# The last adds of a norm's sum of squares moved from VectorE into the mean's matmuls

### Which function is being tuned?

```python
def rms_norm(x, g):
    xf = x.astype(jnp.float32)
    y = xf * lax.rsqrt(jnp.mean(xf * xf, axis=-1, keepdims=True) + NORM_EPS)
    return (y * g.astype(jnp.float32)).astype(x.dtype)
...
def swiglu(h, w1, w3, w2):
    return (jax.nn.silu(h @ w1) * (h @ w3)) @ w2
...
    for l in range(DEPTH):
        g = norm_gains[l]
        x = x + 0.5 * rms_norm(swiglu(rms_norm(x, g[0]), ffn_w1[l, 0], ffn_w3[l, 0], ffn_w2[l, 0]), g[1])
        hn = rms_norm(x, g[2])
        ...
        x = x + rms_norm(mix, g[3])
        x = x + 0.5 * rms_norm(swiglu(rms_norm(x, g[4]), ffn_w1[l, 1], ffn_w3[l, 1], ffn_w2[l, 1]), g[5])
```

### What was edited?

The tree over the residual's squares ends one level earlier, at two tiles, and the pre-norm's mean takes both as operands that accumulate. `add_tail` is gone: the mean of a block's result takes `sumsq` and each of the two (feed-forward) or four (output projection) last squared tiles. The waits and counts follow. In `quad` the second half's spread of the post-norm moves from behind k-step 7 of the first pair to behind k-step 1 of the second; the pre-norm's mean moves from k-step 0 to 2 of the second pair, and its spread from 4 to 6. On VectorE one weight split moves ahead of the pre-norm's diagonal.

```diff
--- before.py
+++ after.py
@@ -81,12 +81,11 @@
     TAIL = [TAIL_FFN if n in POST_FFN else TAIL_WO if n in POST_WO else () for n in range(14)]
     LAST = [len(tail) for tail in TAIL]
 
-
-    SQUARES, ADDS = [4] * 14, [6] * 14
+    SQUARES, ADDS = [4] * 14, [4] * 14
     SQUARES[N_CKV], SQUARES[N_CQ] = KK, KQ
     ADDS[N_CKV], ADDS[N_CQ] = KK - 1, KQ - 1
     for n in POST_FFN + POST_WO:
-        SQUARES[n], ADDS[n] = KD - LAST[n], KD - LAST[n] - 1 + 2 * (LAST[n] - 1)
+        SQUARES[n], ADDS[n] = KD - LAST[n], KD - LAST[n] - 1
 
     SQ0 = [sum(SQUARES[:i]) for i in range(15)]
     A0 = [sum(ADDS[:i]) for i in range(15)]
@@ -578,7 +577,7 @@
             def x_update(t, n, g_post, u, gcol, n_pre):
 
                 last = LAST[n] - 1
-                act.wait_ge(sumsq_added, A0[n] + SQUARES[n] - 1)
+                act.wait_ge(sumsq_added, A0[n + 1])
                 for i in range(LAST[n]):
                     tail_square(n, u, 0, i)
                     tail_y(n, 0, i, g_post)
@@ -858,7 +857,7 @@
             split(U0[6] + 4)
             split(U0[6] + 5)
             ffn(6, N_F3, gain(1, 5, 0))
-            act.wait_ge(sumsq_added, A0[N_F3] + SQUARES[N_F3] - 1)
+            act.wait_ge(sumsq_added, A0[N_F3 + 1])
             for e in range(2):
                 for i in range(LAST[N_F3]):
                     tail_square(N_F3, NU, e, i)
@@ -942,20 +941,11 @@
                 v.tensor_tensor(xT[:, a:b, half(e)], xT[:, a:b, half(e)], y[:, a:b, half(e)], ALU.add
                                 ).then_inc(x_ready, 1)
 
-            def add_tail(n, e):
-
-                for i in range(LAST[n] - 1):
-                    dve.wait_ge(sq_last, SQ_LAST0[n] + LAST[n] * e + i + 1)
-                    dve.wait_ge(sumsq_added, A0[n] + SQUARES[n] - 1 + (LAST[n] - 1) * e + i)
-                    v.tensor_tensor(sumsq[:, half(e)], sumsq[:, half(e)], last_square(n, i)[:, half(e)], ALU.add
-                                    ).then_inc(sumsq_added, 1)
-
             def x_update(t, n, factor, gcol, u, r_end):
 
                 def lo(e, m):
                     gated_split(t, KD * e + m, m, gcol, xg, half(e))
 
-                add_tail(n, 0)
                 post_var(n, 0)
                 post_diag(n, 0, factor)
                 split(u)
@@ -968,8 +958,6 @@
                         split(u + 1)
                     x_group(t, n, e, 2, GROUPS, r_end)
                     for m in range(2, KD):
-                        if e == 0 and m == 4:
-                            add_tail(n, 1)
                         if e == 0 and m == 5:
                             post_var(n, 1)
                         lo(e, m)
@@ -982,9 +970,9 @@
 
                 for e in range(2):
                     dve.wait_ge(sq_ready, SQ0[n] + 2 * e + 2)
-                    for step, w in enumerate((KD // 2, KD // 4, KD // 8)):
+                    for step, w in enumerate((KD // 2, KD // 4)):
                         if step:
-                            dve.wait_ge(sumsq_added, A0[n] + 3 * e + step)
+                            dve.wait_ge(sumsq_added, A0[n] + 2 * e + 1)
                         v.tensor_tensor(sqs[:, 0:w, half(e)], sqs[:, 0:w, half(e)], sqs[:, w:2 * w, half(e)],
                                         ALU.add).then_inc(sumsq_added, 1)
 
@@ -992,8 +980,8 @@
 
                 x_squares(n)
                 norm_var(n)
+                split(u + 4)
                 norm_diag(n, 0, 1.0, T[3])
-                split(u + 4)
                 split(u + 5)
 
             def ffn(st, n_post, kv=None):
@@ -1332,13 +1320,11 @@
             norm_factor(N_PRE5)
             ffn(6, N_F3)
             r_end = R0[6] + results[6]
-            add_tail(N_F3, 0)
             post_var(N_F3, 0)
             post_diag(N_F3, 0, 0.5)
             for group in range(len(OUT_GROUPS)):
                 x_group(X_F3, N_F3, 0, group, OUT_GROUPS, r_end)
                 if group == 1:
-                    add_tail(N_F3, 1)
                     post_var(N_F3, 1)
                 if group == 2:
                     post_diag(N_F3, 1, 0.5)
@@ -1374,13 +1360,13 @@
 
             def mean(n, e=0, width=D, cols=range(TS), parts=None):
 
-                pe.wait_ge(sumsq_added, A0[n + 1] - (LAST[n] - 1 if LAST[n] and e == 0 else 0))
+                pe.wait_ge(sumsq_added, A0[n + 1])
                 if LAST[n]:
                     pe.wait_ge(sq_last, SQ_LAST0[n] + LAST[n] * (e + 1))
                 if EV0[n]:
                     pe.wait_ge(r_ready, EV0[n])
                 if parts is None:
-                    parts = [sumsq[:] if width != D else sqs[:, 0]]
+                    parts = [sumsq[:]] if width != D else [sqs[:, 0], sqs[:, 1]]
                 for c in cols:
                     for i, src in enumerate(parts):
                         ins = t.matmul(norm_bank[e][:, c:c + 1], src[:, c * P:(c + 1) * P], mean_w[width][:],
@@ -1394,7 +1380,7 @@
 
             def post_mean(n, e):
                 mean(n, e, D, range(HT * e, HT * (e + 1)),
-                     [sumsq[:], last_square(n, LAST[n] - 1)[:]])
+                     [sumsq[:]] + [last_square(n, i)[:] for i in range(LAST[n])])
 
             def post_spread(n, e):
                 spread(n, e, half(e))
@@ -1426,11 +1412,11 @@
                         first = by_halves and e == 0
                         if first and (p, k) == (0, 1):
                             post_mean(n_post, 1)
-                        if first and (p, k) == (0, UT - 1):
+                        if first and (p, k) == (1, 1):
                             post_spread(n_post, 1)
-                        if not first and (p, k) == (1, 0):
+                        if not first and (p, k) == (1, 2):
                             mean(n_pre)
-                        if not first and (p, k) == (1, 4):
+                        if not first and (p, k) == (1, 6):
                             spread(n_pre)
                     return after
```

### What does the profiler show before the change?

One profiled execution on the slowest core, in us unless ns is written; L12 is line 12 of the kernel. 1 busy time (PEld: TensorE's weight loads), 2 busy tenths in 40 slices (PEclk: granted clock), 3 DMA queues, 4 the chain that ended last, 5 costly groups with the idle time before them and its releaser, 6 DMA issues.

```text
span 1990.5 us, 25639 instructions
## 1 busy us (share of the span) xinstructions
PE 1940.2 (97%) x9871; PEld 1647.2 (83%) x9871; DVE 980.9 (49%) x1431; ACT 701.2 (35%) x1095; POOL 51.5 (3%) x56
## 2 busy tenths in 40 slices
PE   6999999989999999999999999999999999999998
PEld 5888888978889888888988888889777898888887
DVE  5544432467756644442285444334667574444323
ACT  3323222345545323232253232223455452232222
POOL 0000000011100000000000000000000000000000
PEclk9999999999999999999999999999899999999999
DMA  5333333322213233333233333332211223323331
GB/s 160 86 104 94 96 95 97 85 62 85 75 53 96 85 105 89 100 88 108 82 86 93 105 92 97 95 95 81 64 38 54 64 65 105 103 86 103 98 96 43
DMA packets 344628, 174.63 MB, mean 88 GB/s; under 512 B 12158, under 2 KB 344044, under 8 KB 344556
## 3 DMA queue, kind: packets, MB, share of 16 engines
q1 hardware_dynamic: 341728, 171.47, 30.1%
q10 hardware_dynamic: 2828, 2.15, 0.4%
HBM read 171.50 MB, written 2.10 MB: 87 GB/s over the span
## 4 chain that ended last, share of the span: by engine, by line
PE 86%; DVE 8%; ACT 3%; issue 1%; DMA 1%; POOL 0%; SPq 0%; ACTq 0%; DVEq 0%
PE acc L1358 26%; PE acc L1359 25%; PE acc L1360 25%; PE sco L1358 3%; PE sco L1360 2%; PE sco L1359 2%; DVE xg L912 1%; DVE y L935 1%; DVE sqs L988 1%; DVE xT L942 1%; PE acc L1542 1%; DVE wl L877 1%; PE aux L1386 1%; ACT wh L531 1%; DMA raw<-in_ffn_w_dram 1%
## 5 line engine op out<-in xcount | busy, mean ns | idle before, releaser
L1358 PE MATMUL acc<-xg,wh 128*128 128x512 f32 (+1 forms) x1832 | 687.3, 375 | 7.8 <-DVE xg L1261 3.4
L1359 PE MATMUL acc<-xg,wh 128*128 128x512 f32 (+1 forms) x1832 | 680.8, 372 | 0.0
L1360 PE MATMUL acc<-xg,wl 128*128 128x512 f32 (+1 forms) x1832 | 680.6, 371 | 0.0
L877 DVE TENSOR_TENSOR wl<-raw,wh 128x1024 fp32r<-128x1024 f32 (+1 forms) x332 | 385.6, 1188 | 177.8 <-ACT wh L531 171.4
L1358 PEld LDWEIGHTS acc<-xg,wh 128*128 128x128 f32 x1832 | 346.3, 189 | 70.2 <-issue 4.5
L1359 PEld LDWEIGHTS acc<-xg,wh 128*128 128x128 f32 x1832 | 346.1, 189 | 59.8 <-issue 1.7
L1360 PEld LDWEIGHTS acc<-xg,wl 128*128 128x128 f32 x1832 | 346.2, 189 | 59.6
L531 ACT ACTIVATE wh<-raw 128x1024 fp32r<-128x1024 f32 (+1 forms) x332 | 327.0, 1023 | 138.6 <-PE acc L1360 88.5
L1360 PE MATMUL acc<-hT,wl 128*128 128x512 f32 (+1 forms) x704 | 255.2, 362 | 0.0
L1359 PE MATMUL acc<-hT,wh 128*128 128x512 f32 (+1 forms) x704 | 255.2, 362 | 0.0
L1358 PE MATMUL acc<-hT,wh 128*128 128x512 f32 (+1 forms) x704 | 255.2, 362 | 0.0
(11 more groups left out here) (222 smaller groups left out, 1828.9 us busy)
## 6 DMA issues: line engine op xcount, KB each, us to landing
raw<-in_ffn_w_dram SPq DMA_DIRECT2D x240, 512.0 KB, 4.5
raw<-in_ffn_w_dram SPq DMA_DIRECT2D x32, 384.0 KB, 3.4
raw<-in_moba_w_qkv_dram SPq DMA_DIRECT2D x24, 512.0 KB, 3.7
raw<-in_moba_w_o_dram SPq DMA_DIRECT2D x8, 512.0 KB, 3.9
raw<-in_mla_w_o_dram SPq DMA_DIRECT2D x8, 512.0 KB, 4.0
raw<-in_mla_w_dq_dram SPq DMA_DIRECT2D x4, 512.0 KB, 3.7
raw<-in_mla_w_uq_dram SPq DMA_DIRECT2D x8, 256.0 KB, 3.0
raw<-in_w_ukv_dram SPq DMA_DIRECT2D x16, 128.0 KB, 3.0
```

The lines of the kernel that those rows point to most:

```text
L877: v.tensor_tensor(wl[:, slot, 0:tiles], raw[:, slot, 0:tiles], f32(wh[:, slot, 0:tiles]), ALU.subtract).then_inc(w_lo, 1)
L1358: t.matmul(dst, w_h, m_h, start=start, stop=False)
L1359: t.matmul(dst, w_h, m_l, start=False, stop=False)
L1360: return t.matmul(dst, w_l, m_h, start=False, stop=stop)
```

### What were the times without the change?

| | us |
|---|---|
| median of 3 runs | 1992.74 |
| lowest to highest | 1990.84 to 1992.80 |
| the profiled execution | 1992.74 |
| its span | 1990.5 |
| TensorE (PE) busy | 1940.2 (97%) |
| VectorE (DVE) busy | 980.9 (49%) |
| ScalarE (ACT) busy | 701.2 (35%) |
| GpSimd (POOL) busy | 51.5 (3%) |

### Did it help?

Run time went up by 0.66%.

| | before | after |
|---|---|---|
| median, us | 1992.77 | 2005.26 |
| lowest to highest, us | 1990.84 to 1995.10 | 2004.26 to 2007.34 |
| ratio, 95% interval | | 1.0066, 1.0054 to 1.0080 |
| span of the profiled execution, us | 1990.5 | 2001.7 |

The change makes the kernel 12.5 us slower by the medians (0.63%), and 0.66%, 13.2 us, by the ratio, which is taken over 14 runs of the changed kernel (2004.0 to 2009.2). The forecast was 2000.0 us, in 1993.5 to 2005.0: the direction held, and the time lies just above the range.

The account below looks back on a forecast made before the run. TensorE, busy 97% of the span, was taken as the bound; -9.8 + 14.4 + 3.5 + 0.5 = +8.6 us, with some overlap of new waits, gave 2000 us, range 1993.5 to 2005.

Parts of the forecast that it names:

- What bounds the kernel: Whole kernel: TensorE, busy 97% of the span, so the change is worth idle removed minus work and new waits added.
- The removed waits: Seams between blocks: TensorE's stalls for the squares' last adds vanish, 5.2 us at pre-norms and 4.6 at post-norms, -9.8 us.
- The added passes: Mean's matmuls of pre-norms and post-norms: 128 more passes at 0.11 us each, not hidden behind ordinary matmuls, +14.4 us.
- The late pre-norm spread: Last pair, spread two k-steps later: copy and first multiply end about 0.7 us after it, five seams, +3.5 us.
- The late post-norm spread: Second half's post-norm: VectorE delayed 0.8 to 1.7 us, partly given back by the shorter tree; +0.5 us charged.
- overlap: New waits: some should overlap, so the forecast was 2000 us after a sum of +8.6 us.
- The strongest way to the other side: Shorter add chains free the streamed second half, passes cost half, spread's move nothing: near 1990 us, -9.8 + 7.2 us.

### Why the time rose, and why the forecast was too low

**The cause.** The change does two things. One moves the last adds of the squares from VectorE into the mean's matmuls. The other puts the norm's matmuls behind later k-steps (a k-step is one of the eight feature tiles that a product is summed over), so that VectorE gets the norm's factors later and TensorE waits for it at each seam, the change from one block to the next: new waits of 8.8 us in all. Moving the adds into TensorE's matmuls costs a little more than the waits it removes: with the norm's matmuls put back behind their old k-steps and the adds left on TensorE, the kernel took 1996.8 us, 3.2 us above the kernel before in the same session (0.18%, 0.08% to 0.28%). Putting those matmuls behind later k-steps is the larger part, 8.5 us by the medians, 9.6 by the ratios. (The two medians of the kernel before differ by 0.8 us, so 3.2 and 8.5 miss 12.5 by that much.) Alone, with all adds still on VectorE, the later k-steps cost 4.4 us (0.26%, 0.16% to 0.35%). In these two runs the order of one weight split and the pre-norm's diagonal on VectorE went with the k-steps.

**What bounds the kernel** was said rightly: TensorE was busy 97% of the span, so its passes and waits count, and VectorE's work counts where TensorE waits for it. VectorE lost 13.2 us of busy time, and the kernel got slower.

**The removed waits** did vanish. The forecast took them as 9.8 us, from the idle time of the matmuls. By the idle time of the weight loads, which run one matmul ahead, they were 12.3 us (6.7 for the tree's last add, 5.6 for the tail adds), and starts of the matmuls around one of them agree with the larger figure (0.94 us lost; 0.79 by the matmuls and 0.99 by the loads listed). This term was 2.5 us too small, which made the forecast slower than the right figure would have.

**The added passes** were said rightly: 128 more instructions, 0.11 us each also in a row of twenty, 14.4 us. A pass with one moving column takes about as long as an ordinary matmul of 256 columns (0.12 us), and the weight load of both is of 128 columns. The Trainium skill says in "TensorE: Matmul & The Clock Gate", section "Back-to-back issue gap", that in a stream of weight loads and matmuls both set the spacing; the trace agrees, with 0.11 us for one column and 0.12 for 256. Taken with the removed 12.3 us the exchange is +2.1, and the one wait for the tree that is left with the old places, 1.6 us by the loads, makes it +3.7; measured +3.2. Losses of clock (below) differ between the two profiles as well, so the match is closer than the accounting deserves.

**The late pre-norm spread** came out right in its total and not in its places: the forecast gave 0.7 us at each of five seams, 3.5 us. The new waits for the first scaled results are 1.0 us each at two seams to a feed-forward block, 1.1 us more at the block-sparse attention and 0.5 us in the first block, 3.7 together, and none at the two other seams. The forecast left out the weight split that the change puts ahead of the diagonal on VectorE. Beside it GpSimd's step of the norm (the mean to the power -1/2) takes 1.92 us instead of 1.01 at five pre-norms, and TensorE waits 0.2 us for the diagonal at four of them, 0.8 us. What that order costs by itself was not measured.

**The late post-norm spread** is the step that failed. The forecast saw that it would delay VectorE's second half by 0.8 to 1.7 us, and charged 0.5 us in all, as if TensorE had nearly that much slack at every seam. It doesn't: while VectorE updates the second half, TensorE streams its tiles one by one, and now waits 0.9 us for the third of them at each of five seams, 4.3 us. At one seam VectorE stood idle for 3.83 us until the spread came, 0.89 before. It began its second half 5.3 us later on the clock of the profile, 3.7 of which TensorE was behind by then, so 1.6 us later as TensorE sees it. That is within the forecast's 0.8 to 1.7, and 1.6 against a wait of 0.9 leaves an estimated slack of 0.7 us: the delay was right, and the slack was taken as too large. With that spread alone put back, the wait left the list and the kernel took 2002.5 us, 2.7 us less (4 by the ratios). With 4.3 for 0.5 the forecast's sum is 12.4 instead of 8.6 us. That this is near the measured 12.5 is luck: with the removed waits at 12.3 as well it is 9.9. The 1.3 us that the forecast then took off for overlap had no row behind it.

**The granted clock** was not in the forecast. Behind some means of the output projections, 20 passes long, TensorE runs for 3.4 us at 1.2 GHz (a granted clock of 0.58 over 4 us, matmuls 0.21 us apart where they had been 0.12), about 1.5 us lost each time. It came at three of these four means in the full change and at two with the old places, at 9 of 16 in the four profiled kernels whose means are 20 passes in a row. It came at none in the kernel before or with the output projections' adds put back on VectorE, where the time that the two output-projection seams take over the kernel before fell from 6.4 and 4.9 us to 2.1 each. Twenty passes in a row aren't needed for it: with each mean in two bursts of ten the lower clock came at two of the four all the same, and the kernel took 2008.5 us. Nor is a long mean: with the moves alone, eight passes behind a wait of 1.1 us, it came at one of four, and in the kernel before once at the first pre-norm, eight passes behind a wait of 1.2 us. The Trainium skill ("TensorE: Matmul & The Clock Gate", "What's actually happening") calls these two levels the states of a gate that follows how busy TensorE has been; the trace shows the two levels, and the fall behind one-column passes while TensorE's busy share reads 100%.

**The parts together.** Passes 14.4, less the removed waits 12.3, plus the new waits 8.8 (4.3, 3.7 and 0.8), make 10.9 us without the clock. Three stretches of half clock at 1.5 add 4.5. But the profile of the kernel before had 3.4 us of half clock near its start and 10.2 us in the second attention that the changed kernel lacks. From the starts of the same matmuls in the two profiles they are worth an estimated 1.7 and 2.5 us (the second less a wait of 1.6 us that the full clock uncovers). That leaves 11.2 us, and the spans of the two profiled executions differ by 11.2; the parts are not known as closely as that. In all, the changed kernel's profile has no more time at the lower clock than the kernel before, 20.5 us against 23.9 away from the two ends. So the lower clock lengthens two seams and does not make the kernel slower as a whole in these profiles. What decides where it comes stays open, and so does its share in the 12.5 us of the medians, since it was read from one profiled execution of each kernel.

**The strongest way to the other side**, that shorter add chains free the streamed second half, passes cost half and the move of the pre-norm's spread nothing, was wrong in all three: TensorE waited 4.3 us more for the second half, a pass took the full 0.11 us, and the first scaled results cost 3.7 us.

### What carries over to other kernels?

A matmul with one moving column isn't free on a bound TensorE: it pays the weight load of its stationary operand, here 0.11 us, and an add of 0.42 us on an idle VectorE is cheaper than the four passes that replace it wherever no one waits for it. When a small matmul heads a chain on another engine whose result TensorE streams later, putting it a few k-steps later costs at each seam what the stream lacks in slack. Count the slack tile by tile: here the wait came at the third tile of eight. Independent work put into a gap of the chain isn't free either: here it slowed GpSimd's step beside it from 1.01 to 1.92 us. Two changes that remove the same wait don't add up: a later consumer and a shorter producer are worth that wait once.

### What did the runs show of the hardware?

- The granted clock fell to its lower level for 3.4 us behind rows of one-column passes though TensorE's busy share stayed at 100%. It fell behind 20 passes (three of four times in the full change), behind two bursts of ten with nine or more ordinary matmuls between (two of four), and twice behind eight passes after a wait, of 1.1 us in the kernel with the moves alone and of 1.2 us in the kernel before.
- Idle time read from the weight loads was nearer to the lost time than that read from the matmuls: 0.99 and 0.79 us listed, 0.94 lost. Over 11 waits the two lists differ by 2.5 us.
- GpSimd's step on 128x4 elements took 1.92 us while VectorE ran a weight split of 128x1024 beside it, five times in the full change, and 1.01 us with VectorE idle.
